# GpSimd makes the norm and gate of the delta rule's output; the attention outputs change their buffer

### What is the reference?

```python
# mixer D, gated DeltaNet
o = chunk_gated_delta_rule(q, k, v, g, beta)
o = rmsnorm(o, norm_g) * jax.nn.silu(z.astype(f32).reshape(B, S, D_HEADS, D_HEAD_DIM))
...
# mixer A, differential attention
o = lax.map(block, (qb, jnp.arange(nqb)))
...
o = rmsnorm(o, sub_g, eps=1e-5) * (1.0 - lam_init)
```

### What does the change do?

The two parts of d_norm leave VectorE's list, and with them one step of the delta rule's chain. GpSimd, which already made the inverse root (pool_rsqrt), goes on in the same step d_o with five passes over 128x1024 in fp32: the gate 0.5 + 0.5 tanh, the norm by the root, the gate times z, the norm times its gain, and the product of both. ScalarE's tanh writes dusel as before. The attention outputs `ot` no longer overwrite the buffer of z (zt) but that of dP, so ScalarE's wait for the delta rule's output ahead of the first attention output goes.

```diff
@@ -125,14 +125,13 @@
               ("inv_out", 0), wait, ("inv_in", 0), wait, wait]
     for r in range(LEVELS - BASE):
         chain += [("inv_p", r), ("inv_x", r)]
-    chain += [("d_v0", 0), ("d_s", 0), ("d_ks", 0), ("d_v1", 0), ("d_o", 0), ("d_norm", 0)]
+    chain += [("d_v0", 0), ("d_s", 0), ("d_ks", 0), ("d_v1", 0), ("d_o", 0)]
 
     attn = [[("attn", i)] for i in range(ATTN + 3)]
     last_a = ATTN // 2 - 1 + 3
     attn[last_a + 1].append(("a_sq", 0))
     attn[last_a + 3].append(("a_scale", 0))
     attn[last_a + 5].append(("at_oT", 0))
-    attn[0].insert(0, ("d_norm", 1))
     attn[11].append(("d_oT", 0))
     attn += [[("at_oT", 1)]]
 
@@ -244,7 +243,6 @@
         cdg = in_gates(20, 24).rearrange("p (g c) -> p g c", g=8)
         cpad = in_gates(24, 29)[:, 0:NB * (SEQ + 3)].rearrange("p (b t) -> p b t", b=NB)
         dtmp, dusel = (in_gates(b, b + 4).rearrange("p (t h d) -> p t h d", t=TT, h=HEADS) for b in (24, 28))
-        ot = zt[:, :, :].rearrange("p t (h d) -> p t h d", h=HEADS)
 
         banks_all = ctx.enter_context(nc.psum_tensor("banks_all", [P, 8, 512], F32))
         psum = [banks_all[:, i, :] for i in range(8)]
@@ -274,7 +272,7 @@
 
         SZ = TT * HEADS * P
         dX, dY, dP = (heads_of(work_d[:, i * SZ:(i + 1) * SZ]) for i in range(3))
-        ot_b = dX
+        ot_b, ot = dX, dP
         NBLK = TT * HEADS * NB16
         blocks = work_d[0:NBLK, 2 * SZ:3 * SZ].rearrange("p (n i j) -> p n i j", n=4, i=SIZE)
         bA, bX, bY, bT = (blocks[:, n, :, :] for n in range(4))
@@ -1043,8 +1041,6 @@
                     if i >= 3:
                         b, hd, qt = (i - 3) // 8, (i - 3) % 8 // 2, (i - 3) % 2
                         act.wait_ge(S["at_o_psum"], i - 2)
-                        if i == 3:
-                            act.wait_ge(S["d_out_ready"], 1)
                         if b == 0:
                             copy(ot[:, qt, hd, :], psum[4][:, 0:P], S["at_o_taken"])
                         else:
@@ -1141,6 +1137,18 @@
                 def d_o(_):
                     pool.wait_ge(S["o_ss_ready"], 1)
                     pool_rsqrt(pool, o, 8, 1.0 / P, 1e-6, S["o_rs_ready"])
+                    o.settle()
+                    pool.wait_ge(S["z_tanh"], 1)
+                    pool.wait_ge(S["o_ss_ready"], 1)
+                    v = dtmp.rearrange("p t h d -> p (t h) d")
+                    flat_v = dtmp.rearrange("p t h d -> p (t h d)")
+                    z2 = zt[:, :, :].rearrange("p t d -> p (t d)")
+                    gate = dusel.rearrange("p t h d -> p (t h d)")
+                    o.run(pool.tensor_scalar(gate, gate, 0.5, 0.5, ALU.mult, ALU.add))
+                    o.step(pool.tensor_tensor(v, v, bc_row(rstd[:, 0:8], 8), ALU.mult))
+                    o.run(pool.tensor_tensor(gate, gate, z2, ALU.mult))
+                    o.step(pool.tensor_tensor(v, v, par_of("d_norm").unsqueeze(1).to_broadcast([P, 8, P]), ALU.mult))
+                    o.step(pool.tensor_tensor(flat_v, flat_v, gate, ALU.mult), S["d_out_ready"])
 
                 def a_sq(_):
                     pool.wait_ge(S["a_ss_ready"], 1)
@@ -1416,23 +1424,6 @@
                     o.step(dve.tensor_tensor(sq, TMPD, TMPD, ALU.mult))
                     o.step(dve.tensor_reduce(ss[:, 0:8], sq.rearrange("p t h d -> p (t h) d"), AX, ALU.add),
                            S["o_ss_ready"])
-
-                def d_norm(part):
-
-                    v = TMPD.rearrange("p t h d -> p (t h) d")
-                    z2 = zt[:, :, :].rearrange("p t d -> p (t d)")
-                    o.settle()
-                    if part == 0:
-                        dve.wait_ge(S["z_tanh"], 1)
-                        o.run(dve.scalar_tensor_tensor(z2, dusel.rearrange("p t h d -> p (t h d)"), 1.0,
-                                                       z2, ALU.add, ALU.mult))
-                        dve.wait_ge(S["o_rs_ready"], 1)
-                        o.step(dve.tensor_scalar(rtmp[:, 0:8], rstd[:, 0:8], 0.5, None, ALU.mult))
-                        o.run(dve.tensor_tensor(v, v, bc_row(rtmp[:, 0:8], 8), ALU.mult))
-                        return
-                    o.step(dve.tensor_tensor(v, v, par_of("d_norm").unsqueeze(1).to_broadcast([P, 8, P]), ALU.mult))
-                    o.step(dve.tensor_tensor(v, v, z2.rearrange("p (n d) -> p n d", n=8), ALU.mult),
-                           S["d_out_ready"])
 
                 def attn(i):
 
@@ -1480,6 +1471,7 @@
 
                     o.settle()
                     dve.wait_ge(S["at_o_taken"], 8)
+                    dve.wait_ge(S["o_rs_ready"], 1)
                     o.step(dve.tensor_tensor(dY, ot, ot, ALU.mult))
                     o.step(dve.tensor_reduce(ss[:, 0:8], dY.rearrange("p t h d -> p (t h) d"), AX, ALU.add),
                            S["a_ss_ready"])
@@ -1546,7 +1538,7 @@
                          "d_conv": d_conv, "c_gelu_arg": c_gelu_arg, "c_gelu": c_gelu, "d_silu": silu,
                          "proj": lambda j: split_lo(j + 3),
                          "norm": prepare, "ba": ba_dve, "d_tok": d_tok,
-                         "d_cum": d_cum, "d_kk": d_kk, "inv_x": inv_x, "solve": solve, "d_ks": d_ks, "d_o": d_o, "d_norm": d_norm,
+                         "d_cum": d_cum, "d_kk": d_kk, "inv_x": inv_x, "solve": solve, "d_ks": d_ks, "d_o": d_o,
                          "attn": attn, "a_sq": a_sq, "a_scale": a_scale, "branch": branch, "out": project_out}
                 for what, i in SCHED:
                     if what in steps:
```

### What does the profiler show before the change?

One profiled execution on the slowest core, in us unless ns is written; L12 is line 12 of the kernel. 1 busy time (PEld: TensorE's weight loads), 2 busy tenths in 40 slices (PEclk: granted clock), 3 DMA queues, 4 the chain that ended last, 5 costly groups with the idle time before them and its releaser, 6 DMA issues.

```text
span 1908.2 us, 34441 instructions
## 1 busy us (share of the span) xinstructions
PE 1812.4 (95%) x13336; PEld 1687.7 (88%) x13336; DVE 1527.5 (80%) x1864; ACT 1177.6 (62%) x1412; POOL 44.5 (2%) x37
## 2 busy tenths in 40 slices
PE   7999989989998999989998999999999999999997
PEld 7999979989998999979988889988888888988885
DVE  6986576855556887576769989899999989999996
ACT  4644356434444644446457776687878878887884
POOL 0011000000000010100000000000000000000000
PEclk9999989989999999989999999999999999999999
DMA  7536334455543545434568999899999999999995
GB/s 258 169 124 191 111 111 155 155 221 192 182 152 111 166 144 168 141 105 132 178 256 314 373 373 357 334 391 383 420 410 413 396 410 394 411 421 394 411 408 208
DMA packets 104902, 507.70 MB, mean 266 GB/s; under 512 B 16080, under 2 KB 32720, under 8 KB 57552
## 3 DMA queue, kind: packets, MB, share of 16 engines
q1 hardware_dynamic: 97392, 502.54, 69.1%
q10 hardware_dynamic: 7392, 3.54, 0.7%
HBM read 502.63 MB, written 3.41 MB: 265 GB/s over the span
## 4 chain that ended last, share of the span: by engine, by line
PE 34%; DVE 13%; issue 5%; ACT 0%; DVEq 0%; POOLq 0%; POOL 0%; ACTq 0%
PE banks_all L2145 17%; DVE wm_lo L2481 9%; PE banks_all L2190 6%; PE banks_all L2160 3%; PE banks_all L2175 2%; PE banks_all L2095 1%; PE banks_all L817 1%; PE banks_all L563 1%; PE banks_all L2118 1%; PE banks_all L798 1%; DVE w_lo L1167 1%; DVE acts L2493 1%; DVE work_c L1510 0%; DVE hm L2510 0%; DVE work_c L1512 0%
## 5 line engine op out<-in xcount | busy, mean ns | idle before, releaser
L2481 DVE TENSOR_TENSOR wm_lo<-ring,wm_hi 128x2048 fp32r<-128x2048 f32 x322 | 729.3, 2285 | 5.0 <-ACT wm_hi L2255 4.9
L2255 ACT ACTIVATE wm_hi<-ring 128x2048 fp32r<-128x2048 f32 x322 | 604.7, 1910 | 11.7 <-DMA ring<-moe_units 9.0
L1167 DVE TENSOR_TENSOR w_lo<-raw,w_hi 128x1024 fp32r<-128x1024 f32 x208 | 258.9, 1254 | 125.0 <-ACT w_hi L855 124.4
L2145 PE MATMUL banks_all<-wm_hi,xm 128*128 128x256 f32 x2016 | 291.0, 290 | 19.4 <-DVE xm L2450 18.9
L2145 PEld LDWEIGHTS banks_all<-wm_hi,xm 128*128 128x128 f32 x2016 | 267.1, 194 | 40.6 <-ACT wm_hi L2255 16.4
L855 ACT ACTIVATE w_hi<-raw 128x1024 fp32r<-128x1024 f32 x208 | 217.5, 1052 | 104.8 <-PE banks_all L798 35.3
L2145 PE MATMUL banks_all<-wm_lo,xm 128*128 128x256 f32 x1792 | 257.8, 287 | 9.7 <-DVE wm_lo L2481 9.5
L2145 PEld LDWEIGHTS banks_all<-wm_lo,xm 128*128 128x128 f32 x1792 | 234.5, 195 | 14.2 <-DVE wm_lo L2481 13.4
L563 PE MATMUL banks_all<-x_hi,w_hi 128*128 128x256 f32 x1088 | 162.3, 293 | 0.3 <-ACT x_hi L425 0.3
L563 PE MATMUL banks_all<-x_lo,w_hi 128*128 128x256 f32 x1088 | 155.1, 286 | 0.9 <-DVE x_lo L433 0.9
L563 PE MATMUL banks_all<-x_hi,w_lo 128*128 128x256 f32 x1088 | 153.5, 284 | 0.0
(11 more groups left out here) (380 smaller groups left out, 2335.9 us busy)
## 6 DMA issues: line engine op xcount, KB each, us to landing
ring<-moe_units SPq DMA_DIRECT2D x336, 1024.0 KB, 8.3
raw<-mix_units SPq DMA_DIRECT2D x208, 512.0 KB, 3.9
work_c<-dense_units SPq DMA_DIRECT2D x16, 1024.0 KB, 4.8
raw<-dense_units SPq DMA_DIRECT2D x12, 1024.0 KB, 4.8
dcv<-dense_units SPq DMA_DIRECT2D x5, 1024.0 KB, 4.7
h<-x SPq DMA_DIRECT2D x2, 512.0 KB, 4.1
gates<-cdiag SPq DMA_DIRECT2D x2, 512.0 KB, 7.9
flat_u<-work_e ACTq DMA_DIRECT2D x2, 512.0 KB
```

The source lines that it names most:

```text
L1167: o.run(dve.tensor_tensor(w_lo[pair_of(u)][cut], raw[u % MIX_SLOTS][cut], w_hi[pair_of(u)][cut].bitcast(F32), ALU.subtract), S["unit_lo"])
L2145: last = pe.matmul(out, x_st[a][:, k, :], w[b][:, k, :], start=(j == 0 and k == 0), stop=(j == len(products) - 1 and k == KD - 1))
L2255: act.activation(pair_at(p, place)[0], slot_at(place), ACT.Copy).then_inc(S["unit_hi"], 1)
L2481: dve.tensor_tensor(b, slot_at(place), a.bitcast(F32), ALU.subtract).then_inc(S["unit_lo"], 1)
```

### What were the times without the change?

| what | value |
|---|---|
| median time of 3 runs | 1909.93 us (1909.9 to 1910.44) |
| the profiled execution's own time | 1910.36 us |
| its span | 1908.2 us |
| PE busy in the span | 95% |
| DVE busy | 80% |
| ACT busy | 62% |
| POOL (GpSimd) busy | 44.5 us (2%) |

### What did the forecast say?

VectorE's order was taken to set the pace where the change acts. Per layer 7.2 + 2.4 - 1.2 - 1.0 = 7.4 us; 14 us for both layers, less about 1 for disturbed VectorE, gave 1897 us (1891 to 1905).

### Faster or slower?

About level: a run takes 0.17% more time than it did.

| | before | after |
|---|---|---|
| median time | 1911.2 us (20 runs, 1906.28 to 1914.71) | 1914.85 us (20 runs, 1910.93 to 1918.53) |
| the profiled execution's own time | 1910.36 us | 1912.92 us |
| its span | 1908.2 us | 1910.9 us |
| POOL (GpSimd) busy | 44.5 us | 64.2 us |
| DVE busy | 1527.5 us | 1528.2 us |

The ratio after to before is 1.0017, with a 95% interval of 1.001 to 1.0025: the kernel became slower, by about 3.3 us (1.9 to 4.8) by this ratio; the two medians differ by 3.65 us. VectorE gave up four passes of 1.23 us per layer, and yet its busy time did not fall.

The account below looks back on a forecast made before the run.

Parts of the forecast that it names:

- VectorE loses four passes and the wait for the root, some 6.9 us.: Between sum of squares and first scores: four 1.23 us passes, a short one, 1.53 us root wait; some 6.9 us.
- A new wait of about 1.2 us for the sum of squares.: TensorE ends its half at 226.94; first scores need the sum of squares, done at 227.99: about 1.2 us wait.
- About 1 us still ahead of the first transpose, and GpSimd's passes off the path.: One half less covers the first item's latency, about 1 us idle; GpSimd's 12 us end 40 us before their reader.
- the strongest way to a slower kernel: At attention's start, GpSimd's passes and VectorE slow each other beyond twice their times; idle time stays, about 1916 us.
- the class within 0.2%: Whole kernel's time changes by at most 0.2%, chance 0.08; faster beyond that 0.87, slower beyond that 0.05.
- 2.4 us of low clock saved per layer.: After TensorE's idle time, three groups of eight matmuls take 1.91 us instead of 1.12; about 2.4 us lost.
- 7.4 us a layer gained if nothing else happens.: Attention start, per layer: 7.2 idle plus 2.4 low clock, minus new waits of 1.2 and 1.0, gives 7.4 us.
- What is gained reaches the end.: TensorE is nearly fully busy after this stage, so the gain, 14 us for both layers, should reach the end.

### Why was the prediction wrong?

Forecast were 1897 us (1891 to 1905); measured were 1914.85 beside 1911.2 before, a ratio of 1.0017 (1.001 to 1.0025). The main cause: GpSimd's five passes and VectorE's instructions on SBUF wait for each other, and here they met at the first attention item, for which TensorE waits. Four VectorE instructions were stretched by 6.07 us together, and TensorE's wait ahead of the first transpose was 6.93 us; with the passes left out it was 0.88. Over both layers, from TensorE's first product of the delta rule's output to its first matmul of the branch projections (the stretch), the passes cost 13.2 us (202.58 us with them, 189.36 without). With five such passes of no use added to the kernel before, on a buffer that nobody reads then, the stretch grew by 11.3 us and the kernel took 1926.01 us beside 1910.55: it is their presence that costs, not the order or a wait for their result.

- *VectorE loses four passes and the wait for the root, some 6.9 us.* Right: the time from the start of the reduction of the squares to the first scores on VectorE fell from 10.5 to 2.5 us, of which about 1.2 us is a remainder pass that moved behind the scores.
- *A new wait of about 1.2 us for the sum of squares.* Right: 1.19 us in both layers.
- *About 1 us still ahead of the first transpose, and GpSimd's passes off the path.* This is the step that failed. The 1 us held only where GpSimd made no passes beside the first item (0.88 us); with GpSimd working there it was 6.93 and 6.94 us. I had put GpSimd's passes off the path because their reader comes 40 us later, and had allowed about 1 us for both layers for a disturbed VectorE. When a result is needed says nothing about whom its making holds up. The mechanism was the one named as the strongest way to a slower kernel, put at about 1916 us. Slower by over 0.2% had a chance of 0.05; the measured 0.17% lies in the class within 0.2%, which had 0.08. I had asked whether the engines would slow each other to more than twice their times, and a VectorE pass of 0.28 us took 2.00, one of 0.35 took 2.45; of GpSimd's passes one took 3.21 and, held back by one attention item, 2.34, so more than double holds for VectorE alone.
- *2.4 us of low clock saved per layer.* This hung on the long wait going away. It stayed, and with it the low clock: 0.53 of full in the window from 830 to 840 us, against 0.51 before. Without the passes the clock from 240 to 260 us was 1.00. The size was read from layer 1 alone, where three groups of eight matmuls took 2.07, 1.91 and 1.91 us instead of 1.22, 1.12 and 1.12; in layer 0 the third took 1.26, so about 1.8 us were there to save.
- *7.4 us a layer gained if nothing else happens.* Too much, though not by what made the forecast fail: without the passes the stretch was 5.6 and 6.6 us shorter than before, 12.1 us for both layers. The other waits did not stay as they were: once the long wait is gone, TensorE waits 0.68 us ahead of the second and of the fourth transpose, where behind the long wait it had none and 0.22.
- *What is gained reaches the end.* Supported, but not in full: with VectorE making the norm and gate eight items later and GpSimd only its root, the stretch was 5.5 us shorter and the kernel took 1906.85 us beside 1911.33 (ratio 0.9979, 0.9968 to 0.999, so 2 to 6 us). The kernel without the passes can't answer it: it took 2225.56 us, as more expert passes were run.

As a sum over both layers of that stretch, against the kernel before: starting the attention one half earlier with VectorE's passes still in front +2.0 us; taking these passes away -14.1; GpSimd's passes +13.2; together +1.1. Each of these is read from one trace a kernel. The two large terms stand clear of scatter; +2.0 and +1.1 hardly do, as the two layers of the kernel before differ by 1.0 us (100.25 and 101.23) with the same wait, the low clock having lasted longer in one. The measured loss is about 3.3 us (1.9 to 4.8). The two traces differ by 1.5 us more ahead of the stretch, where the kernels are the same. The starts of the stretch in all seven traces lie between 222.1 and 225.1 us; the two earliest have a granted clock of 1.00 and 0.99 from 0 to 222 us, the other five 0.98. Whether the rest of the loss is more than this scatter stays open. With the order and the buffer of the change alone, and the norm and gate on VectorE ahead of the first scores, the kernel took 1915.69 us beside 1910.55 (ratio 1.0028, 1.0017 to 1.0038): by time it is slower than the kernel before and isn't told from the changed one. So the earlier start pays only where nothing holds VectorE up.

The Trainium skill, page "SBUF — State Buffer", section "Who interferes with whom", states that VectorE and GpSimd share one pair of SBUF ports under an exclusive lock. A VectorE instruction with two inputs in SBUF contends there with a GpSimd instruction that reads SBUF; so does one in a two-port mode, as `tensor_scalar` can have, and who issues first then keeps the pair for the whole instruction. This case's trace agrees: the two passes with both inputs in SBUF took 2.94 and 2.45 us for 1.22 and 0.35, the `tensor_scalar` of 128x128 took 2.00 for 0.28, each ending within 0.15 us of a GpSimd pass or, for the first, by its times, having waited one out; the pass with an input in PSUM and the reduction stayed at 0.69.

### What carries over to other kernels?

Work given to GpSimd can come back on VectorE as waiting: here four passes of 1.23 us a layer left VectorE, and 6.07 us of stretched instructions came. Look at which VectorE instructions fall beside it, and at who waits for these, before looking at who reads GpSimd's result. Short instructions can suffer most for their size: a pass of 0.28 us waited out one of 2.35. To free a critical place, moving the work in time on the same engine did more (1906.85 beside 1911.33 us) than moving it to the other engine at the same time (1914.85 beside 1911.2 us).

### What did the runs show of the hardware that was not expected?

- The holding-up goes both ways and does not follow size. A `tensor_scalar` of only 128x2 took 0.70 us where it takes 0.17, ending with GpSimd's pass; one of 128x1 (L1462) beside the next GpSimd pass took 0.21, as before. GpSimd's gate-times-z pass took 3.21 us where it met VectorE's remainder pass, and 2.34 where the passes were held back.
- The second instruction of GpSimd's root (128x8) took 2.52 us in the kernel before, beside a VectorE pass with two SBUF inputs, and 1.64 in the changed one, where that pass is gone.
